# Forget-gate attention of a prompt: values as the stationary operand, softmax sums by VectorE and GpSimd

**Trace summary.** The page is one execution under the profiler, slowest core; times in us unless marked ns, Lnnn a source line. Parts: engine busy times, 40 slices in busy tenths (PEclk is TensorE's granted clock), DMA queues, the critical chain, the costliest instruction groups (busy, mean ns, idle before and its releaser), DMA issues. The chain is left out here.

```text
span 3304.1 us, 55145 instructions
## 1 busy us (share of the span) xinstructions
PE 3146.9 (95%) x22242; PEld 2953.1 (89%) x22242; DVE 1809.9 (55%) x2709; ACT 1098.2 (33%) x1983; POOL 1627.0 (49%) x1048
## 2 busy tenths in 40 slices
PE   8999988899999999999999998999899999999998
PEld 8999967799999999998887687788759999999998
DVE  5973167626655677772012254555555755576775
ACT  5320155323333433341001234233232433343334
POOL 4444223445777778773221122111104577777775
PEclk9999989999999999999999999899999999999999
DMA  4122323231444554424132323000132244464431
GB/s 152 39 85 64 90 54 74 51 109 49 150 141 142 188 187 143 147 81 152 55 107 72 92 45 63 8 6 8 53 126 91 88 148 143 143 230 138 141 125 68
DMA packets 336849, 334.49 MB, mean 101 GB/s; under 512 B 72285, under 2 KB 257135, under 8 KB 336180
## 3 DMA queue, kind: packets, MB, share of 16 engines
q1 hardware_dynamic: 331068, 330.52, 31.8%
q10 hardware_dynamic: 5528, 0.45, 0.1%
HBM read 226.28 MB, written 95.83 MB: 97 GB/s over the span
## 5 line engine op out<-in xcount | busy, mean ns | idle before, releaser
L2334 PE MATMUL ps<-u_r,wslots_r 128*128 128x272 f32 x5400 | 702.1, 289 | 6.0 <-ACT hn L2465 2.5
L2334 PEld LDWEIGHTS ps<-u_r,wslots_r 128*128 128x128 f32 x5400 | 688.2, 189 | 7.8 <-issue 4.5
L2334 PE MATMUL ps<-hn_r,wslots_r 128*128 128x272 f32 x2856 | 516.8, 290 | 4.8 <-ACT u L2465 4.5
L2334 PE MATMUL ps<-low_r,wslots_r 128*128 128x272 f32 x2544 | 474.4, 288 | 3.9 <-POOL wslots_r L2558 1.9
L2334 PEld LDWEIGHTS ps<-hn_r,wslots_r 128*128 128x128 f32 x2856 | 420.5, 190 | 5.5 <-issue 4.7
L2669 DVE TENSOR_TENSOR xT<-xT,ps 128x544 f32<-128x544 f32 x448 | 314.6, 716 | 181.6 <-PE ps L2334 181.3
L2334 PEld LDWEIGHTS ps<-low_r,wslots_r 128*128 128x128 f32 x2544 | 379.3, 189 | 5.0 <-POOL wslots_r L2558 2.5
L1816 PE MATMUL ps<-hn_r,wslots_r 128*128 128x364 f32 (+1 forms) x1392 | 272.2, 329 | 0.6 <-DVE Z L2019 0.6
L2558 POOL TENSOR_TENSOR wslots_r<-rawm,wslots_r 128x512 fp32r<-128x512 f32 x150 | 226.9, 1517 | 73.1 <-ACT wslots_r L2447 73.1
L2558 POOL TENSOR_TENSOR wslots_r<-rawn,wslots_r 128x512 fp32r<-128x512 f32 x128 | 200.0, 1567 | 93.6 <-ACT wslots_r L2447 93.5
L1816 PEld LDWEIGHTS ps<-hn_r,wslots_r 128*128 128x128 f32 x1392 | 235.5, 188 | 4.7 <-issue 1.8
(11 more groups left out here) (731 smaller groups left out, 6280.1 us busy)
## 6 DMA issues: line engine op xcount, KB each, us to landing
hidden_rows<-u SPq DMA_DIRECT2D x112, 272.0 KB
u<-hidden_rows SPq DMA_DIRECT2D x56, 544.0 KB, 4.0
low<-hidden_rows SPq DMA_DIRECT2D x32, 544.0 KB, 4.6
hidden_rows<-hn SPq DMA_DIRECT2D x64, 272.0 KB, 2.0
rawm<-in_w_down SPq DMA_DIRECT2D x64, 256.0 KB
raw<-in_w_in_even SPq DMA_DIRECT2D x28, 512.0 KB, 3.5
rawm<-in_w_up SPq DMA_DIRECT2D x56, 256.0 KB
hidden_rows<-low SPq DMA_DIRECT2D x48, 272.0 KB, 2.1
```

The source lines that it names most:

```text
L2334: m = pe.matmul(acc(i)[:, c], r32(w), r32(moved[:, qw * c:qw * (c + 1)]), start=start, stop=stop, skip_group_check=True)
```

**Timings so far.**

| what | value |
|---|---|
| time, median of 3 runs | 3303.87 us (3303.82 to 3304.84) |
| profiled execution: time, span | 3305.94 us, 3304.1 us |
| busy share: TensorE matmul, VectorE, ScalarE, GpSimd | 95%, 55%, 33%, 49% |
| the stage's matmuls of scores and values | from 1890.8 to 2037.4 us |

**Reference program.**

```
def fox_attend(q, F_q, q_pos, k, v, F_k, k_pos):
    logits = (jnp.einsum('bqhd,bkhd->bhqk', q, k).astype(jnp.float32) * HEAD_DIM ** -0.5
              + jnp.moveaxis(F_q, 2, 1)[..., None] - jnp.moveaxis(F_k, 2, 1)[:, :, None, :])
    p = masked_softmax(logits, k_pos[None, :] <= q_pos[:, None])
    return jnp.einsum('bhqk,bkhd->bqhd', p, v)
```

**Change tried.** The values of a head now are the stationary operand (128 keys by 64), and the exponentials stream: even blocks of queries into the lower column half of the array, odd blocks into the upper half. The product comes out with the head dimension in partitions, so that the transposes on TensorE and the copies on ScalarE are left out. The columns of ones are left out too. The exponentials of a unit are added up over key blocks by VectorE (into sumA) and, for two key blocks of a second unit, by GpSimd (into sumB); a matmul with ones then sums over the keys, two steps after the unit's last. VectorE turns these sums by 32x32 transposes, takes reciprocals, turns them back, and multiplies, once for each half. There are five buffers for exponentials, values load in two DMAs, not sixteen, and the copies of a head go in the order decay, queries, row of the head before, keys.

```
             def values_of(a):
-                for i in range(4 * a, 4 * a + 4):
-                    v = O["p_fox_kv"][0, 0, P * i:P * (i + 1), 1].rearrange("t (j x) d -> t j x d", x=2)
-                    for x in (0, 1):
-                        sp.dma_start(V[:, i, :, 2 * HD * x:2 * HD * x + HD], v[:, :, x, :]).then_inc(s[f"v{a}"], 16)
+                sp.dma_start(V[:, 4 * a:4 * a + 4, :], O["p_fox_kv"][0, 0, 512 * a:512 * (a + 1), 1].rearrange("(i t) h d -> t i (h d)", t=P)) \
+                    .then_inc(s[f"v{a}"], 16)
...
-            for h in range(1, H):
-                if h >= 2:
-                    copy_keys(sp, h)
-                    copy_decay(sp, h)
-                    copy_queries(sp, h)
+            row(sp, 1, 0)
+            for h in range(2, H):
+                sp.wait_ge(pe_.sem, pe_.at(("qk", last[2 * h - 3])))
+                copy_decay(sp, h)
+                copy_queries(sp, h)
+                row(sp, h - 1, 1)
+                copy_keys(sp, h)
                 row(sp, h, 0)
-                row(sp, h, 1)
+            row(sp, H - 1, 1)
...
-                for b in range(max(0, kt - 4 * q), 4):
-                    mm = pe.matmul(out(u)[:, b, :], prob[:, n % 3, P * b:P * (b + 1)], V[:, kt, h // 2, HD * (h % 2):HD * (h % 2) + 2 * HD],
-                                   start=(kt == 0 and b == 0), stop=(kt == 4 * q + b), skip_group_check=True)
+                b0 = max(0, kt - 4 * q)
+                for x in (0, 1):
+                    k0 = (b0 - x + 1) // 2
+                    if k0 < 2:
+                        mm = pe.matmul(out(u)[half(x), P * k0:2 * P], V[:, kt, HD * h:HD * (h + 1)], blocks(weights(n), x)[:, k0:2],
+                                       start=(kt == 0), stop=(n == last[u]), skip_group_check=True)
...
+            def denominator(u):
+                h, q = units[u]
+                need(dve_, ("sum", by_dve_last[u]))
+                for x in (0, 1):
+                    mm = pe.matmul(out(u)[half(x), 2 * P:4 * P], C["ones"][:, 0:64], blocks(sumA[u % 2], x), start=True, stop=not q, skip_group_check=True)
+                if q:
+                    need(pool_, ("sum", first[u] + 3))
+                    for x in (0, 1):
+                        mm = pe.matmul(out(u)[half(x), 2 * P:4 * P], C["ones"][:, 0:64], blocks(sumB, x), start=False, stop=True, skip_group_check=True)
+                mm.then_inc(pe_.sem, pe_.mark(("den", u)))
...
+                    nc.gpsimd.tensor_tensor(sumB, sumB, weights(n), ALU.add).then_inc(pool_.sem, pool_.mark(("sum", n)))
...
+            def add_up(n):
+                u, kt = steps[n]
+                c = width(n)
+                need(act_, ("exp", n))
+                need(pe_, ("pv", first[u]))
+                for v in summed[:1]:
+                    need(dve_, ("sum", v))
+                step(("sum", n), V_.tensor_tensor(sumA[u % 2][:, c:512], sumA[u % 2][:, c:512], weights(n)[:, c:512], ALU.add))
...
-                step(("sum", u), V_.tensor_scalar(rec[:, u % 2, :], o[:, :, HD * (1 - h % 2)], 1e-30, None, ALU.max))
...
+                step(("cols", u), V_.transpose(cols, o[:, 2 * P:4 * P]))
...
+                step(("den", u), V_.tensor_scalar(cf, cols.rearrange("p (c b) -> p c b", b=32)[:, :, 0], 1e-30, None, ALU.max))
...
+                step(("rec", u), V_.reciprocal(cf, cf))
...
+                step(("rows", u), V_.transpose(rows2.rearrange("p (c b) -> p c b", b=32), cf.unsqueeze(2).to_broadcast([P, 8, 32])))
...
+                for y in (0, 1):
+                    to = blocks(mix[own[x], 4 + j, 512 * q:512 * (q + 1)], y)
+                    step(("out", u) if y else ("out0", u), V_.tensor_tensor(to, o[half(y), 0:2 * P].rearrange("p (k t) -> p k t", t=P),
+                                                                            rows2[half(y)].rearrange("p (k t) -> p k t", t=P), ALU.mult))
```

More of the change, by code:

```diff
@@ L3351, in nsa_ahead @@
     return 16 * 9
+FOX_PROBS = 5
 def fox_attention(pr, I, O, C, W, T, mix, two, rest, ps):
@@ L3361, in fox_attention @@
     nF = two([8, 2, NPROMPT])
-    V, prob, mixq = rest([P, NC, 4, 3 * HD]), rest([P, 3, 512]), rest([P, NC, 2, HD])
-    kf = rest([P, 4, NPROMPT])
-    part, nm, rec = two([P, 2, NC, 2]), two([P, 2, NC]), two([P, 2, 4])
+    V, kf = rest([P, NC, H * HD]), rest([P, 4, NPROMPT])
+    prob, sumA, sumB = rest([P, FOX_PROBS, 512]), [rest([P, 512]), rest([P, 512])], rest([P, 512])
+    cols, rows2, cf = rest([P, 2 * P]), rest([P, 2 * P]), rest([P, 8])
+    part, nm = two([P, 2, NC, 2]), two([P, 2, NC])
     nr = two([4, 2, 2, P])
@@ L3392, in fox_attention @@
     at_step = {n: [] for n in range(-1, N)}
-    turn_step, mix_step, prep_step = {}, {}, {}
+    turn_step, prep_step = {}, {}
     for m, (h, i, a, b) in enumerate(tops):
@@ L3401, in fox_attention, with weights @@
             prep_step[last[2 * h - 3]] = h
-    for u, (h, s) in enumerate(units):
-        if h % 2:
-            mix_step[min(last[u] + 2, N)] = (h // 2, s)
+    close_at = {min(last[u] + 2, N): u for u in range(len(units))}
+    in_ring = [n for n in range(N) if steps[n][1] > units[steps[n][0]][1]]
+    by_pool = [n for n in in_ring if steps[n][1] in (2, 3) and units[steps[n][0]][1]]
+    by_dve = [n for n in in_ring if n not in by_pool]
+    def weights(n):
+        u, kt = steps[n]
+        if kt == 0:
+            return sumA[u % 2]
+        return prob[:, in_ring.index(n) % FOX_PROBS, :] if n in in_ring else sumB
     def width(n):
@@ L3420, in out, with half, blocks @@
         def out(u):
-            return bank(ps, 5 + u % 2).rearrange("p (b d) -> p b d", d=2 * HD)
+            return bank(ps, 5 + u % 2)
+        def half(x):
+            return slice(64 * x, 64 * x + 64)
+        def blocks(t, x):
+            return t.rearrange("p (k x t) -> p x k t", x=2, t=P)[:, x]
         def high_of(h):
@@ L3529, in turn @@
                     need(dve_, ("nr", h - 1, 1) if q == 0 else ("nr", h, 0))
-                for v in mixed[:1]:
-                    need(act_, ("mix",) + v)
                 pe.transpose(MISC[0:4, 0:P], nm[:, h % 2, 4 * q:4 * q + 4], C["ident"][:]).then_inc(pe_.sem, pe_.mark(("nr", h, q)))
@@ L3537, in values @@
                 need(act_, ("exp", n))
-                if n == 0:
-                    need(pool_, "v_ones")
                 if n in (0, first[1]):
-                    pe.wait_ge(s["v0" if n == 0 else "v1"], 16 * 8)
+                    pe.wait_ge(s["v0" if n == 0 else "v1"], 16)
                 if n == first[u] and u >= 2:
                     need(dve_, ("out", u - 2))
-                for b in range(max(0, kt - 4 * q), 4):
-                    mm = pe.matmul(out(u)[:, b, :], prob[:, n % 3, P * b:P * (b + 1)], V[:, kt, h // 2, HD * (h % 2):HD * (h % 2) + 2 * HD],
-                                   start=(kt == 0 and b == 0), stop=(kt == 4 * q + b), skip_group_check=True)
@@ L3547, in values @@
-                mm.then_inc(pe_.sem, pe_.mark(("pv", n)))
[L3549 to L3558, removed]
@@ L3559, in _ @@
-            mixed, turned = [], []
+                b0 = max(0, kt - 4 * q)
[4 more added lines that the diff above has]
+                                       start=(kt == 0), stop=(n == last[u]), skip_group_check=True)
+                mm.then_inc(pe_.sem, pe_.mark(("pv", n)))
+            def denominator(u):
[8 more added lines that the diff above has]
+                mm.then_inc(pe_.sem, pe_.mark(("den", u)))
@@ L3560, in _ @@
+            by_dve_last = {u: max(n for n in by_dve if steps[n][0] == u) for u in range(len(units))}
+            turned = []
             for x in (0, 1):
@@ L3591, in _ @@
                     values(n)
-                if n in mix_step:
-                    blend(*mix_step[n])
-                    mixed.insert(0, mix_step[n])
+                if n in close_at:
+                    denominator(close_at[n])
         @block.scalar
@@ L3626, in _ @@
                     need(pe_, ("qk", n))
-                    if n >= 3:
-                        need(pe_, ("pv", n - 3))
-                    nc.scalar.activation(prob[:, n % 3, c:512], S(n)[:, c:512], ACT.Exp).then_inc(act_.sem, act_.mark(("exp", n)))
+                    if n in in_ring and in_ring.index(n) >= FOX_PROBS:
+                        v = in_ring[in_ring.index(n) - FOX_PROBS]
+                        need(pe_, ("pv", v))
+                        need(pool_ if v in by_pool else dve_, ("sum", v))
+                    elif n not in in_ring and u >= 2 and not (kt and u == 1):
+                        need(pe_, ("den", u - 2))
+                    nc.scalar.activation(weights(n)[:, c:512], S(n)[:, c:512], ACT.Exp).then_inc(act_.sem, act_.mark(("exp", n)))
                 if n in prep_step:
@@ L3634, in _ @@
                     q_high(h)
[L3635 to L3638, removed]
         @block.gpsimd
@@ L3662, in _ @@
             q_low(1)
-            pool.wait_ge(pool_.sem, pool_.count)
```

(50 more changed lines are left out.)

**Effect.** The kernel needs nearly the same time, 0.5% more.

The changed kernel takes 3322.49 us (median of 5 runs, 3317.37 to 3325.91), the kernel before 3304.84 us beside it: a ratio of 1.005, 95% interval 1.0036 to 1.0065. It is slower by about 18 us. The profiled execution took 3318.35 us.

The account below looks back on a forecast made before the run. The prediction took TensorE to set the pace, busy 18.73 of 20 us in the forget-gate attention. Terms of +5 (TensorE), -8 (copies) and +7 us (VectorE) summed to +4 us: 3307 us, range 3292 to 3322.

Parts of the forecast that it names:

- 0.36 for slower: Whole kernel: chance 0.36 of slower, beside 0.27 for faster and 0.37 for within 0.2%.
- +5 (TensorE): TensorE in the forget-gate attention: sums by ones and shape changes outweigh savings, about 0.6 us worse per head, 5 us.
- 8 (copies): Copies before the maxima: queries sent before keys remove most of TensorE's 1.45 us wait in six heads, some 8 us.
- 7 us (VectorE): VectorE's reductions, which TensorE's maxima need every second chunk: new waiting on each head, 7 us in all.
- 0.9 us of new waiting on each head: TensorE's maxima, waiting for reductions from VectorE, which works in order: 0.9 us per head.
- 3.4 to 3.8 us a head: VectorE's adds of exponentials: 2048 columns per head at 1.7 to 1.9 ns a column, 3.4 to 3.8 us.
- strongest way to a slower kernel: VectorE becomes the limit outright, closing a unit amid the maxima: about 3320 us; no chance of its own given.
- 0.64 us for a full key block: Value products: only the middle two of four passes overlap, so a full block takes 0.64 us instead of 0.86.
- full overlap as the way to 3290 us: Value products: column halves of neighbouring blocks overlap fully, 3290 us possible; no chance of its own given.
- 6.0 forecast: Value products on TensorE: 6.0 us per head instead of 7.7.
- 1.7 forecast: New sums over keys by ones on TensorE: about 1.7 us per head.
- 1 us that no row of it showed: Changes of array shape on TensorE: perhaps 1 us per head, an estimate.

Follow-up runs that it names:

- narrow adds: Changed kernel, but VectorE adds up only 8 columns of each block of exponentials, leaving the sums incomplete: 3318.94 us, ratio 1.0043.
- short transposes: Changed kernel with 8-column adds on VectorE, which also transposes only 32 of 256 columns of sums and reciprocals per unit: 3310.13 us, ratio 1.0013.

**Why the time came out above the forecast.**

**Direction and size.** The forecast was 3307 us, hardly a change, with 3292 to 3322 as the range and 0.36 for slower; the kernel took 3322.49 us, half a microsecond above the range. The sum was +5 (TensorE) - 8 (copies) + 7 us (VectorE); on 3303.87 us it gives 3308. Over eight heads the runs put these terms at about 0, -6 and +20 us, +14 of the measured +18 (estimates, from the periods of five heads and, for the copies, from the time). The term that failed is VectorE's: 0.9 us of new waiting on each head were forecast, and 2.5 us came, about half of it for a reason that was not in the sum.

**Main cause: TensorE waits for VectorE's adds, which stand behind GpSimd.** The adds were priced by their columns, 3.4 to 3.8 us a head. Undisturbed they cost less, 26.1 us in eight heads or 3.3 each, but in the changed kernel they took 41.1 us, 5.1 a head. A head is worked on in two units, halves of its queries, and the adds of the second units fall where GpSimd prepares the operands of a later head: 2024 ns for 384 columns, against 558 ns for the same width elsewhere. An add of 8 columns met there took up to 2394 ns, so it is a wait for GpSimd's operation and not a rate. TensorE's sums by ones, the matmuls that add up the exponentials over the keys, wait for these adds, 5.5 us of idle time in five heads. With GpSimd's preparation of heads 2 to 7 cut to an eighth, and VectorE's work unchanged, the adds fell to 558 ns, this idle time went away, the period of a head (from one head to the next) fell from 20.64 to 19.32 us, and the time to 3310.97 us. So 1.3 of the 1.6 us by which a head had grown over the kernel before (19.06) went away, and two thirds of the loss in time. Against the kernel before with the new copy order (18.06), it is 1.3 of 2.6 us.

The Trainium skill, page "SBUF — State Buffer", section "SBUF: two separate sides", says that VectorE and GpSimd share a pair of ports under an exclusive lock, held for a whole instruction, which a VectorE operation with two SBUF inputs takes when GpSimd's operation reads SBUF. By that rule an add waits for the rest of GpSimd's operation, whatever its width; the 8-column adds agree.

**VectorE as the limit.** The prediction named this as the strongest way to a slower kernel, at about 3320 us, by a unit's division in the midst of the maxima, whose chunks TensorE makes and VectorE reduces in turn. The time is right and the mechanism was there, but it is only about half of the loss, so the time is in part luck. The maxima, which wait for the reduction two chunks earlier, kept TensorE idle for 4.1 us in five heads, just behind a division; counted from start to start, TensorE needs 1.2 us a head more there than with the copies alone reordered. This is near the 0.9 us forecast. With narrow adds and short transposes on VectorE 0.9 us are left; that the rest of the division causes them was read from the timeline, and no run leaves it out. When 0.43 us a head of TensorE's work was left out, the time was 3320.05 us, within the spread of the runs: VectorE set the pace.

**TensorE: its saving is real and is spent again.** The prediction let only the middle two of four passes overlap, 0.64 us for a full key block plus a change of shape, and named a full overlap as the way to 3290 us. In fact all four overlap: four passes of 128 columns in both halves take 0.37 us, two in one half alone 0.36. A full block takes 0.58 us, change of shape included, where the two passes of 256 columns of one half stream in 0.43 (twice 0.214, an estimate). So the value products come to 5.92 us a head where VectorE and GpSimd are both relieved (narrow adds, short transposes, short preparation), against 6.0 forecast: the size was met by two errors that cancel, a fuller overlap and about 0.15 us more per step. With the copies alone reordered they take 8.00, and the transposes, now gone, 0.42. Against this stand 1.50 us for the sums by ones (1.7 forecast) and 1.0 us around the column halves. For the latter the prediction had put 1 us that no row of it showed. The operation ahead of a value product lasts about 0.09 us longer in 8 of 12 steps (0.15 instead of 0.06 behind a mask of the maxima, 0.17 instead of 0.08 behind one of the scores), and the first pass of the scores about 0.02 us longer. So 2.5 us are saved and 2.5 spent, where 0.6 us worse was forecast. On TensorE alone there was nothing to win, so every wait for VectorE was loss.

The Trainium skill, page "TensorEngine Tiling (Array Packing)", section "Key Properties", says that tiles work independently and that a change of tiling mode drains the array. The 0.37 against 0.36 us agrees with the first, the 0.09 us with the second.

**VectorE's load.** Its share was forecast as 16 us of a head of 17.5 us, but the head took 19.06 us before the change and 18.06 with the new copy order alone; no row shows 17.5. Measured, VectorE was busy 17.51 of 20 us.

**Copies.** The forecast was 8 us, from a wait of 1.45 us in six heads. That wait was one of the longer ones; over five heads it was 1.1 us each. The new order alone, in the kernel before, gave 1.0 us a head and 5.7 us in all (3299.16 against 3304.81 us). The mechanism was right, the size a third too large.

**What stays open.** The profiled executions differ by 12.4 us, the medians by 17.7. The rest goes along with the mean clock (0.973 against 0.976 is 8 us between two runs of the changed kernel); in two profiled executions the time that TensorE spends at 1.2 GHz at the start of the stage differs. Whether the change itself prolongs that time was not tried.

**What to carry to other kernels.**

Before giving VectorE additions with both operands in SBUF, look at what GpSimd does in the same stretch: here they cost up to the end of GpSimd's operation, whatever their columns. Then ask which operation of TensorE waits for each of VectorE's, and what stands ahead of that one in VectorE's order. An operation that is shorter on TensorE pays only net of the sums and shape changes that it brings, step by step; count both. And a change in several parts should be timed in parts: here the new copy order alone was worth 5.7 us, hidden under a loss four times as large from the rest.

**What the runs showed that was not expected.**

Two column halves overlap fully even when each gets its two passes in a row: four passes of 128 columns take 0.37 us, and two in one half alone 0.36; four passes of 256 columns take 0.58 us. An 8-column add on VectorE can last 2394 ns beside a GpSimd operation of 2.37 us.
